# Hybrid attention encoder on 8 cores: uneven dealing of the gate products over the steps of differential attention, and an earlier load for the sliding-window stage

## The chip, the cores and the metric

One Trainium2 chip, all 8 of its NeuronCores. Each core has TensorE (PE), VectorE (DVE), ScalarE (ACT), GpSimd (POOL) and SyncE (SP, which here only issues DMAs); they run side by side and wait for each other through semaphores. The time of a run is the device time of the slowest core, in microseconds (us), lower is better.

## The reference, cut to what matters

One layer, D_MODEL = 1024, over a sequence of 2048 tokens (cores 0 to 5) and one of 512 (cores 6 and 7). Three attention branches read one projection, are gated, projected and merged:

```python
h = rms_norm(x, norm_g[l])
p = jnp.einsum('btd,dc->btc', h, w_in[l])
(qa, ka, va, za, qb, kb, vb, zb, qc, kc, vc, zc, ga, gb, gc) = jnp.split(p, SPLIT_POINTS, axis=-1)
oa = diff_attention(qa, ka, va.reshape(B, T, H_A, 2 * HEAD_DIM), lam, lam_init, subln_g_a[l])
ob = neighbourhood_attention(qb, kb, vb.reshape(B, T, H_B, HEAD_DIM), rpb_b[l])
oc = sliding_window_attention(qc, kc, vc.reshape(B, T, KV_C, HEAD_DIM), sink_c[l])
ya = jnp.einsum('btw,wd->btd', oa * jax.nn.silu(za), w_proj_a[l])      # yb, yc alike
m = jax.nn.sigmoid(ga) * ya + jax.nn.sigmoid(gb) * yb + jax.nn.sigmoid(gc) * yc
x = x + jnp.einsum('btd,de->bte', m, w_out[l])
```

In differential attention a head has two maps over all keys, `a = p[:, :, 0] - lam * p[:, :, 1]`, each the softmax of its scores plus a distance term.

## The kernel before, in words

Each core owns 3 tiles of 128 query tokens (`OWN`) and runs six stages: values, queries and keys, attention A (differential, 4 heads, tiles named `aa_`), grid attention (8 heads, `gw_`), sliding attention (8 heads, `sw_`), merge (`mrg_`). A stage ends where its `Block` ends: every engine gathers at a barrier, GpSimd too, before the next stage's first instruction.

The projections that give the gates (`z`, `g`) are cut into **jobs**. A job is one 128-column block: 24 matmuls of 128x384 ("products": 8 slices of the contraction by 3, since each fp32 operand is split in a high and a low part). Jobs 0 to 6 are dealt between the attention matmuls of stage A, 7 to 10 in the grid stage, 11 to 21 in the sliding stage. The weights of job j pass through a ring of three buffers: a DMA of 512 KB (`load_w`, L995, from `in_w_mrg` into `keep_x1`, `keep_w_raw2` or `keep_x0`), ACT's copy to the high part (`high_w`, L1005), POOL's subtraction for the low part (`low_w`, L1012). The job's first product waits for `low_w`. When its last product is done, ACT copies the sum out (`take_gate`, L881) and makes the high part of job j+3, which waits until that job's DMA has landed. Each engine runs its instructions in order, so whatever stands behind such a wait waits too.

**Stage A** has 12 units (head by own tile) and 15 steps. In step s PE does, four times over ("quarters"): a score block of unit s (L922, L923: four 128x512 matmuls), some products (L1023), a quarter of the output matmuls of unit s-3 (`apply`, L945), four transposes of unit s-2 (`turn_maps`, L934). DVE adds the distance to each score block and takes the maximum (`scores_of`, L821); ACT exponentiates each map (L864); POOL scales map 0 (L803, after DVE's reciprocal L854); DVE combines the two maps (`combine`: L834, the 128x1 product L836, the large multiply-add L839), between its second and third score block of the next unit. A score block waits until the one before last is masked; so the first score block of a step waits for DVE's third block of the step before, which stands behind `combine`. ACT's order in a step is: output of an older unit (L877), exponent of map 1 of the unit before, two copies of transposed maps (L872), exponent of map 0, two copies, then the weights' work.

The list `begun` says ahead of which unit POOL makes the low part of which job. SP issues in order the operands of the heads (`load_map`, L705 and L709), the distances (`aa_dist`), the values (`aa_v`) and the first weights. `share_out` deals the jobs by weights per piece: before, 3 products in each quarter of steps 0 to 13 and none in step 14.

**Sliding stage.** 24 units and 28 steps; PE alternates about 9.4 products with the scores of a unit (L1218, L1219), then transposes (L1230) and output matmuls (L1242). SP loads at its start, in this order: keys and queries of head 0, the distances `slide_dist`, the values, the other heads.

Of the kernel before, what the change touches and what calls it, by code (L numbers as in the profile page):

```python
# [723 lines left out]
def stage_attend_a(nc, t, const, h, ring, gates, jobs, near, near_in, maps, ahead, o):  # L724
# [15 lines left out]

    assert len(jobs) * PRODUCTS % (4 * (steps - 1)) == 0 and (steps - 1) % len(jobs) == 0
    pieces = share_out(jobs, [1] * 4 * (steps - 1) + [0] * 4)
    ending = [ending_jobs(pieces[4 * n:4 * n + 4]) for n in range(steps)]

    begun = [[], [1], [2]] + [[j + 3 for j in ending[n]] for n in range(2, steps)]
    begun[2] += [j + 3 for n in range(2) for j in ending[n]]
    with ExitStack() as ctx:
# [112 lines left out]
        def _(act):  # L860
# [190 lines left out]
def stage_attend_window(nc, t, const, tag, h, ring, gates, jobs, o, n_kv, k_name, q_tile, v_name, see, keys, table, sink, first_weight,  # L1051
                        space, ahead=None):

# [219 lines left out]

def stage_attend_grid(nc, t, const, h, ring, gates, jobs, near, bias_in, space_r, first_in, o):

    w, slots = SEE_B * P, len(bias_in)
    with ExitStack() as ctx:
# [12 lines left out]
        table = {"load": load, "before": before, "of": lambda u: bias[u % slots], "scale": lambda a: 1.0}  # L1290
        stage_attend_window(nc, t, const, "gw", h, ring, gates, jobs, o, H_B, "k_b", 4, "v_b", SEE_B, KEYS_B, table, False, 81, space_r, first_in)


def stage_attend_slide(nc, t, const, h, ring, gates, jobs, space_r, o):

    w = SEE_C * P
    with ExitStack() as ctx:
        pool = Pool(nc, ctx, "slide", const["sems"])
        dist = pool.sb("dist", [P, OWN, w])
        dist_in = pool.sem("dist_in")  # L1300

# [4 lines left out]
        def load(sp, u, masked):
            if u == 0:
                sp.dma_start(dist[:], t["dist_c"]).then_inc(dist_in, 16)

        table = {"load": load,  # L1310
                 "before": before, "of": lambda u: dist[:, u % OWN, :], "scale": slope_c}
        stage_attend_window(nc, t, const, "sw", h, ring, gates, jobs, o, KV_C, "k_c", 8, "v_c", SEE_C, KEYS_C, table, True, 1, space_r)

# [227 lines left out]
def build_program(nc, t):  # L1541
# [10 lines left out]
    with ExitStack() as ctx:  # L1552
# [69 lines left out]
        place = lambda j: z[Z_EARLY + j] if j < N_ZJ else g[j - N_ZJ]  # L1622
        stage_attend_grid(nc, t, const, h, ring, place, range(GRID_FROM, SLIDE_FROM), near, bias_in, space_r, first_in, o_b)
# [2 lines left out]
        stage_attend_slide(nc, t, const, h, ring, place, range(SLIDE_FROM, MERGE_FROM), space_r, o_c)
# [137 lines left out]
```

## Time and profile before

| | |
|---|---|
| median of 3 runs | 877.98 us (877.8 to 878.57) |
| the profiled execution's own time | 878.98 us |
| its span, slowest core (core 1) | 877.2 us |
| spans of the eight cores | 863.4 to 877.2 us |
| PE busy | 814.1 us, 93% of the span |
| DVE, ACT, POOL busy | 482.4, 414.7, 304.8 us |

The span is from the first to the last instruction of a core; the execution's own time is 1.8 us longer. All rows below are of core 1 unless they say otherwise. A busy time is the time in which an engine had an instruction in work; matmuls overlap, so their pace is the distance between two starts, not the length of one.

### The profile page before, as it was taken

Reading aid. Unit: us, or ns where it says so; the run is one execution under the profiler, and the core shown is the slowest. Engines: PE = TensorE matmul, PEld = TensorE weight load, DVE = VectorE, ACT = ScalarE, POOL = GpSimd, SP = SyncE. Lnnn points to the kernel's source line nnn. Section 1 sums busy time; section 2 is a strip of 40 time slices with the busy share of each in tenths; the row PEclk is TensorE's granted clock in tenths of the full one; section 3 lists DMA queues with packets and bytes.
Section 4 is the critical chain, followed back from the end, with each engine's and each line's share of the span. In section 5 each row is a group of like instructions: output and inputs, shape, how many; then the busy total and the mean of one; then the engine's idle time right before and its main releaser. Section 6 shows DMA issues by size and latency. Waiting matters only on the chain. (4 is left out here: it accounts for less than half of the span.)

```text
span 877.2 us, 13169 instructions; the slowest of 8 cores (863.4 to 877.2 us)
## 1 busy us (share of the span) xinstructions
PE 814.1 (93%) x4906; PEld 766.5 (87%) x4906; DVE 482.4 (55%) x896; ACT 414.7 (47%) x794; POOL 304.8 (35%) x170
## 2 busy tenths in 40 slices
PE   5999999899999999997799999898989999999986
PEld 3788789899999999996688888888979998899986
DVE  3555522127877889972776666034515663936721
ACT  4543331034444455543566656255546667673320
POOL 4100041124344356462643444130013332557661
PEclk9999999999999999998899999999999999999998
DMA  6453334124364364569967270299838222324543
GB/s 194 118 166 120 109 96 153 45 73 124 121 166 119 125 166 147 178 182 269 251 151 186 72 194 25 78 258 248 210 102 212 72 73 73 99 82 125 152 147 117
DMA packets 64945, 122.72 MB, mean 140 GB/s; under 512 B 7281, under 2 KB 40305, under 8 KB 63474
## 3 DMA queue, kind: packets, MB, share of 16 engines
q1 hardware_dynamic: 61570, 109.82, 45.3%
q10 hardware_dynamic: 3312, 12.06, 4.6%
q8 instruction: 40, 0.66, 0.3%
q14 instruction: 23, 0.19, 0.1%
HBM read 96.49 MB, written 25.36 MB: 139 GB/s over the span
## 5 line engine op out<-in xcount | busy, mean ns | idle before, releaser
L1012 POOL TENSOR_TENSOR keep_turns<-keep_x,keep_turns 128x1024 fp32r<-128x1024 f32 (+1 forms) x43 | 90.0, 2094 | 162.1 <-ACT keep_turns L1005 162.1
L664 DVE RECIPROCAL qk_qk<-qk_qk 128x384 f32<-128x384 f32 (+3 forms) x47 | 113.4, 2413 | 24.9 <-ACT qk_qk L621 24.9
L502 POOL TENSOR_TENSOR early_lo<-keep_x,early_hi 128x1024 fp32r<-128x1024 f32 x25 | 60.0, 2400 | 79.6 <-ACT early_hi L498 79.6
L587 POOL TENSOR_TENSOR qk_qk_lo<-qk_qk,qk_qk_hi 128x384 fp32r<-128x384 f32 (+3 forms) x47 | 46.1, 980 | 80.0 <-ACT qk_qk_hi L629 80.0
L692 PE MATMUL qk_acc<-keep_turns,early_hi 128*128 128x416 f32 (+2 forms) x208 | 68.1, 327 | 3.7 <-PEq L135 3.7
L803 POOL TENSOR_TENSOR aa_prob<-aa_prob,aa_stat 128x2048 f32<-128x2048 f32 x12 | 43.2, 3601 | 76.9 <-DVE aa_stat L854 76.9
L692 PE MATMUL qk_acc<-keep_q_hi,early_hi 128*128 128x384 f32 x200 | 67.1, 336 | 2.0 <-POOL early_lo L502 1.1
L693 PE MATMUL qk_acc<-early_kv_lo,early_hi 128*128 128x416 f32 (+2 forms) x208 | 68.0, 327 | 0.0
L694 PE MATMUL qk_acc<-keep_turns,early_lo 128*128 128x416 f32 (+2 forms) x208 | 68.0, 327 | 0.0
L693 PE MATMUL qk_acc<-keep_q_lo,early_hi 128*128 128x384 f32 x200 | 66.9, 334 | 0.0
L694 PE MATMUL qk_acc<-keep_q_hi,early_lo 128*128 128x384 f32 x200 | 66.9, 334 | 0.0
L422 PE MATMUL val_pair<-early_hi,keep_turns 128*128 128x512 f32 (+1 forms) x152 | 59.4, 390 | 2.9 <-POOL early_lo L308 1.5
L611 ACT ACTIVATE keep_z_early<-qk_acc 128x384 f32<-128x384 f32 (+3 forms) x47 | 22.2, 473 | 78.5 <-PE qk_acc L694 72.1
L424 PE MATMUL val_pair<-early_hi,early_kv_lo 128*128 128x512 f32 (+1 forms) x152 | 57.7, 380 | 0.0
L423 PE MATMUL val_pair<-early_lo,keep_turns 128*128 128x512 f32 (+1 forms) x152 | 57.7, 380 | 0.0
L1012 POOL TENSOR_TENSOR keep_turns<-keep_w_raw,keep_turns 128x1024 fp32r<-128x1024 f32 (+1 forms) x21 | 42.0, 2002 | 44.7 <-ACT keep_turns L1005 44.7
L1005 ACT ACTIVATE keep_turns<-keep_x 128x1024 fp32r<-128x1024 f32 (+1 forms) x43 | 38.7, 899 | 39.4 <-PE mrg_acc L1023 28.6
L308 POOL TENSOR_TENSOR early_lo<-val_w_raw,early_hi 128x640 fp32r<-128x640 f32 (+1 forms) x12 | 18.4, 1542 | 110.4 <-ACT early_hi L266 110.4
L945 PE MATMUL aa_o_ps<-aa_turned,aa_v 128*128 128x128 f32 x384 | 50.6, 276 | 4.7 <-ACT keep_o_a L877 4.7
L945 PEld LDWEIGHTS aa_o_ps<-aa_turned,aa_v 128*128 128x128 f32 x384 | 48.6, 191 | 6.7 <-issue 6.0
L872 ACT ACTIVATE aa_turned<-aa_turn 128x512 f32<-128x512 f32 x48 | 28.6, 599 | 50.9 <-PE aa_turn L934 50.6
L922 PE MATMUL aa_score<-keep_turns 128*128 128x512 f32 x96 | 43.5, 453 | 9.8 <-PEq L526 5.6
(195 smaller groups left out, 2237.1 us busy)
## 6 DMA issues: line engine op xcount, KB each, us to landing
keep_x<-in_w_qk SPq DMA_DIRECT2D x25, 512.0 KB, 5.8
keep_turns<-q SPq DMA_DIRECT2D x96, 96.0 KB, 7.0
keep_turns<-k_a SPq DMA_DIRECT2D x16, 512.0 KB, 8.1
keep_x<-in_w_mrg ACTq DMA_DIRECT2D x15, 512.0 KB, 3.4
keep_x<-in_x SPq DMA_DIRECT2D x12, 512.0 KB, 3.9
keep_x<-in_w_mrg SPq DMA_DIRECT2D x12, 512.0 KB, 3.8
keep_near<-in_bias_b SPq DMA_DIRECT2D x15, 320.0 KB, 9.9
v_a<-val_v_out SPq DMA_DIRECT2D x16, 256.0 KB, 2.6
```

What stands on the lines that cost most here:

```text
L422: pe.matmul(out, hi[:, k, cols], w_hi[:, k, w], start=(k == 0), stop=False)
L423: pe.matmul(out, hi[:, k, cols], w_lo[:, k, w], start=False, stop=False)
L424: last = pe.matmul(out, lo[:, k, cols], w_hi[:, k, w], start=False, stop=(k == KD - 1))
L502: pool_e.tensor_tensor(w_lo[n % n_w], w_raw[n % 2], w_hi[n % n_w].bitcast(F32), ALU.subtract).then_inc(w_low, 1)
L587: pool_e.tensor_tensor(qk_lo[m % 2][:, 0:w], qk[m % 2][:, 0:w], qk_hi[m % 2][:, 0:w].bitcast(F32), ALU.subtract).then_inc(lo_ready, 1)
L664: dve.reciprocal(r[:, 0:w], r[:, 0:w]).then_inc(inv_ready, 1)
L692: pe.matmul(out, w_hi[s][:, k, :], hi[:, k, cols], start=(k == 0), stop=False)
L693: pe.matmul(out, w_hi[s][:, k, :], lo[:, k, cols], start=False, stop=False)
L694: last = pe.matmul(out, w_lo[s][:, k, :], hi[:, k, cols], start=False, stop=(k == KD - 1))
L922: pe.matmul(score[n % 2][:, b:b + 512], q_hi[s][:, rows], k[s][:, cols], start=True, stop=False)
L945: last = pe.matmul(o_ps[:], v[u // OWN % 2][:, m, :], turned[u % 2][:, m, :], start=(m == 0), stop=(m == KEYS_A - 1))
L1012: pool_e.tensor_tensor(w_lo[j % n][:, 0:ks, :], raw[j % n][:, 0:ks, :], w_hi[j % n][:, 0:ks, :].bitcast(F32), ALU.subtract).then_inc(w_low, 1)
```

## The change

Two edits in stage A, one between the grid and the sliding stage. (1) The products are dealt as 6 a quarter in steps 0 to 2 (one whole job in each), and 2 a quarter in steps 3 to 14. (2) The weights' work follows: SP loads w1 and w2 ahead of the first distance and w3 ahead of the second; ACT makes the high parts of jobs 1 and 2 in step 0; POOL's `begun` is one unit earlier. (3) The keys and queries of the sliding stage's head 0 and its distances get buffers of their own and are loaded by SP at the end of its grid-stage queue.

```diff
-    pieces = share_out(jobs, [1] * 4 * (steps - 1) + [0] * 4)
+    shares = [6] * 12 + [2] * (4 * steps - 12)
+    assert sum(shares) == len(jobs) * PRODUCTS
+    pieces = share_out(jobs, shares)
     ending = [ending_jobs(pieces[4 * n:4 * n + 4]) for n in range(steps)]
-    begun = [[], [1], [2]] + [[j + 3 for j in ending[n]] for n in range(2, steps)]
-    begun[2] += [j + 3 for n in range(2) for j in ending[n]]
+    begun = [[1], [2]] + [[] for n in range(steps - 1)]
+    for n in range(steps):
+        begun[n + 1] += [j + 3 for j in ending[n]]
...
-                        load_w(sp, c + 1)
+                        load_w(sp, 2 * c + 1)
+                        if c == 0:
+                            load_w(sp, 2)
                         sp.dma_start(dist[c + 1], t["dist_a"][:, c + 1, :]).then_inc(dist_in[c + 1], 16)
...
-                if a == 0:
-                    load_w(sp, 3)
...
-                if step < 2:
-                    high_w(act, step + 1)
+                if step == 0:
+                    high_w(act, 1)
+                    high_w(act, 2)
                 if step == 1:
                     load_w(act, 4)
...
+        if first:
+            k[0], q_hi[0], q_lo[0] = first
...
-            if not ahead:
-                load_one(0)
...
+            if after:
+                after(sp)
...
+        slide_first = (keep.sb("slide_k", [P, KEYS_C * P], F32R)[:], keep.sb("slide_q_hi", [P, TQ], F32R)[:],
+                       keep.sb("slide_q_lo", [P, TQ], F32R)[:])
+        slide_dist = keep.sb("slide_dist", [P, OWN, SEE_C * P])
+        slide_in, slide_dist_in = keep.sem("slide_in"), keep.sem("slide_dist_in")
+        def load_slide(sp):
+            load_head(sp, t, "k_c", 0, 0, (8, 0), slide_first[1], slide_first[2], slide_first[0], slide_in)
+            sp.dma_start(slide_dist[:], t["dist_c"]).then_inc(slide_dist_in, 16)
```

ACT's queue at the start of stage A, before (L864 exponents, L1005 high parts, L995 weight DMAs, L881 copies of a finished job, L872 copies of transposed maps):

```order
L864 ACTIVATE aa_prob00,aa_stat0<-aa_prob00,aa_stat0 128x2048
L1005 ACTIVATE keep_turns<-keep_x1 128x1024
L864 ACTIVATE aa_prob10,aa_stat0<-aa_prob10,aa_stat0 128x2048
L864 ACTIVATE aa_prob01,aa_stat1<-aa_prob01,aa_stat1 128x2048
L1005 ACTIVATE keep_turns<-keep_w_raw2 128x1024
L995 DMA keep_x1<-in_w_mrg 128x1024
L881 ACTIVATE keep_z4<-aa_acc 128x384
L1005 ACTIVATE keep_turns<-keep_x0 128x1024
L864 ACTIVATE aa_prob10,aa_stat1<-aa_prob10,aa_stat1 128x2048
```

And now (the lines are 2 to 3 further down: L866, L1008, L998, L883):

```order
L866 ACTIVATE aa_prob00,aa_stat0<-aa_prob00,aa_stat0 128x2048
L1008 ACTIVATE keep_turns<-keep_x1 128x1024
L1008 ACTIVATE keep_turns<-keep_w_raw2 128x1024
L883 ACTIVATE keep_z4<-aa_acc 128x384
L1008 ACTIVATE keep_turns<-keep_x0 128x1024
L866 ACTIVATE aa_prob10,aa_stat0<-aa_prob10,aa_stat0 128x2048
L866 ACTIVATE aa_prob01,aa_stat1<-aa_prob01,aa_stat1 128x2048
L998 DMA keep_x1<-in_w_mrg 128x1024
L998 DMA keep_w_raw2<-in_w_mrg 128x1024
L883 ACTIVATE keep_z5<-aa_acc 128x384
L1008 ACTIVATE keep_turns<-keep_x1 128x1024
L866 ACTIVATE aa_prob10,aa_stat1<-aa_prob10,aa_stat1 128x2048
```

The high parts of w2 and w3 now stand ahead of the exponent of unit 0's map 1, and the high part of w4 (the second from `keep_x1`) ahead of the exponent of unit 1's map 1.

POOL's queue at the same place, before:

```order
L803 TENSOR_TENSOR aa_prob00<-aa_prob00,aa_stat0 128x2048
L1012 TENSOR_TENSOR keep_turns<-keep_x1,keep_turns 128x1024
L803 TENSOR_TENSOR aa_prob01<-aa_prob01,aa_stat1 128x2048
L1012 TENSOR_TENSOR keep_turns<-keep_w_raw2,keep_turns 128x1024
L1012 TENSOR_TENSOR keep_turns<-keep_x0,keep_turns 128x1024
L803 TENSOR_TENSOR aa_prob02<-aa_prob02,aa_stat0 128x2048
```

And now:

```order
L1015 TENSOR_TENSOR keep_turns<-keep_x1,keep_turns 128x1024
L805 TENSOR_TENSOR aa_prob00<-aa_prob00,aa_stat0 128x2048
L1015 TENSOR_TENSOR keep_turns<-keep_w_raw2,keep_turns 128x1024
L1015 TENSOR_TENSOR keep_turns<-keep_x0,keep_turns 128x1024
L805 TENSOR_TENSOR aa_prob01<-aa_prob01,aa_stat1 128x2048
L1015 TENSOR_TENSOR keep_turns<-keep_x1,keep_turns 128x1024
L805 TENSOR_TENSOR aa_prob02<-aa_prob02,aa_stat0 128x2048
```

Each low part (L1012, now L1015) has moved up by one unit, so two of them now follow unit 0's scaling.

ACT's queue at the end of stage A, from the last four copies of transposed maps to the barrier, before:

```order
L872 ACTIVATE aa_turned1<-aa_turn1 128x512
L881 ACTIVATE keep_z10<-aa_acc 128x384
L1005 ACTIVATE keep_turns<-keep_x0 128x1024
L877 ACTIVATE keep_o_a<-aa_o_ps 128x128
L995 DMA keep_w_raw2<-in_w_mrg 128x1024
L877 ACTIVATE keep_o_a<-aa_o_ps 128x128
L747 UNCONDITIONAL_BRANCH
```

And now:

```order
L874 ACTIVATE aa_turned1<-aa_turn1 128x512
L879 ACTIVATE keep_o_a<-aa_o_ps 128x128
L883 ACTIVATE keep_z10<-aa_acc 128x384
L1008 ACTIVATE keep_turns<-keep_x0 128x1024
L879 ACTIVATE keep_o_a<-aa_o_ps 128x128
L998 DMA keep_w_raw2<-in_w_mrg 128x1024
L749 UNCONDITIONAL_BRANCH
```

The copy of job 6's sum and the high part of w9 (from `keep_x0`) have moved from step 13 to step 14, behind the output copy of unit 10.

## Rows read from the trace of the kernel before

**Rows 1.** Spans of two cores (span, mean granted TensorE clock).

```profile
core 1: 877.2 us, clock 0.985
...
core 4: 872.9 us, clock 0.981
```

**Rows 2.** Windows: length, busy PE, PEld, DVE, ACT, POOL; clock, DMA share, GB/s.

```profile
405.89:437.37 31.48, 24.94 (x101) 20.69 (x101) 21.42 (x49) 16.30 (x18) 14.28 (x5) 0.83 1.02 272
437.37:559.56 122.19, 118.09 (x805) 108.14 (x804) 75.20 (x168) 71.77 (x102) 47.96 (x15) 1.00 0.47 119
559.56:566.32 6.76, 3.81 (x33) 3.68 (x33) 0.00 (x0) 2.37 (x5) 2.35 (x1) 1.00 0.26 80
```

**Rows 3.** Timeline of PE, steps 0 and 2: start, length, instruction, [idle before].

```profile
413.38 0.40 PE L922 MATMUL aa_score<-keep_turns 128*128 128x512 f32 x1
...
414.31 0.34 PE L1023 MATMUL aa_acc<-keep_q_hi,keep_turns 128*128 128x384 f32 x1
414.49 0.35 PE L1023 MATMUL aa_acc<-keep_q_lo,keep_turns 128*128 128x384 f32 x1
...
424.30 0.79 PE L922 MATMUL aa_score<-keep_turns 128*128 128x512 f32 x1 [3.50 <-DVE aa_stat L821]
...
426.17 0.52 PE L1023 MATMUL aa_acc<-keep_q_hi,keep_turns 128*128 128x384 f32 x1
```

**Rows 4.** Timeline of POOL in stage A.

```profile
418.02 2.41 POOL L1012 TENSOR_TENSOR keep_turns<-keep_x,keep_turns 128x1024 fp32r<-128x1024 f32 x1
...
459.35 3.60 POOL L803 TENSOR_TENSOR aa_prob<-aa_prob,aa_stat 128x2048 f32<-128x2048 f32 x1 [6.01 <-DVE aa_stat L854]
470.47 3.60 POOL L803 TENSOR_TENSOR aa_prob<-aa_prob,aa_stat 128x2048 f32<-128x2048 f32 x1 [7.53 <-DVE aa_stat L854]
...
482.65 3.60 POOL L803 TENSOR_TENSOR aa_prob<-aa_prob,aa_stat 128x2048 f32<-128x2048 f32 x1 [6.01 <-DVE aa_stat L854]
```

**Rows 5.** Timeline of DVE, combining unit 0, then a score block.

```profile
418.95 1.49 DVE L836 TENSOR_TENSOR aa_stat<-aa_stat,keep_neg_lam 128x1 f32<-128x1 f32 x1
420.48 2.35 DVE L839 SCALAR_TENSOR_TENSOR aa_prob<-aa_prob,aa_stat 128x2048 f32<-128x2048 f32 x1
...
423.01 1.22 DVE L821 CUSTOM_DVE_ANT_0 aa_prob<-aa_score,aa_dist 128x1024 f32<-128x1024 f32 x1
```

**Rows 6.** Timeline of ACT: first exponent, and the high part of w3.

```profile
412.09 2.01 ACT L864 ACTIVATE aa_prob<-aa_prob,aa_stat 128x2048 f32<-128x2048 f32 x1 [4.96 <-DVE aa_stat L828]
...
429.92 1.06 ACT L1005 ACTIVATE keep_turns<-keep_x 128x1024 fp32r<-128x1024 f32 x1 [7.61 <-DMA keep_x<-in_w_mrg]
```

**Rows 7.** DMA issues of w1, w2, w3 (at 405.86, 406.70, 408.12), w4 (420.46): us to landing.

```profile
keep_x<-in_w_mrg SPq DMA_DIRECT2D x1, 512.0 KB, 7.1
...
keep_w_raw<-in_w_mrg SPq DMA_DIRECT2D x1, 512.0 KB, 11.2
...
keep_x<-in_w_mrg SPq DMA_DIRECT2D x1, 512.0 KB, 21.8
...
keep_x<-in_w_mrg ACTq DMA_DIRECT2D x1, 512.0 KB, 6.0
```

**Rows 8.** The same DMA of w4 on core 3.

```profile
keep_x<-in_w_mrg ACTq DMA_DIRECT2D x1, 512.0 KB, 13.4
```

**Rows 9.** Timeline of ACT and PE, end of stage A.

```profile
560.46 1.06 ACT L1005 ACTIVATE keep_turns<-keep_x 128x1024 fp32r<-128x1024 f32 x1
...
561.83 3.81 PE L945 MATMUL aa_o_ps<-aa_turned,aa_v 128*128 128x128 f32 x32 [2.27 <-ACT keep_o_a L877]
```

**Rows 10.** Timeline of POOL and PE, sliding stage to merge.

```profile
733.83 2.35 POOL L1012 TENSOR_TENSOR keep_turns<-keep_x,keep_turns 128x1024 fp32r<-128x1024 f32 x1 [3.79 <-ACT keep_turns L1005]
...
736.32 0.41 PE L1023 MATMUL mrg_acc<-keep_q_hi,keep_turns 128*128 128x384 f32 x1 [1.30 <-PEq L1073]
```

**Rows 11.** Timeline of PE, sliding stage: scores of units 0 and 2.

```profile
655.21 0.44 PE L1218 MATMUL sw_score<-keep_turns 128*128 128x384 f32 x1 [2.64 <-DMA keep_turns<-q]
...
661.85 0.42 PE L1218 MATMUL sw_score<-keep_turns 128*128 128x384 f32 x1
```

More of the change, by code:

```diff
@@ L1051, in stage_attend_window @@
 def stage_attend_window(nc, t, const, tag, h, ring, gates, jobs, o, n_kv, k_name, q_tile, v_name, see, keys, table, sink, first_weight,
-                        space, ahead=None):
+                        space, ahead, first=None, after=None):
     units = H_B * OWN
@@ L1087, in stage_attend_window @@
         acc = [pool.ps(f"acc{s}", [P, TQ]) for s in range(n_acc)]
-        head_in, v_in = ([ahead] if ahead else [pool.sem("head_in")]) + pool.sems("head_in", H_B - 1), pool.sems("v_in", n_v)
+        head_in, v_in = [ahead] + pool.sems("head_in", H_B - 1), pool.sems("v_in", n_v)
         scored, masked, max_ready = pool.sem("scored"), pool.sem("masked"), pool.sem("max_ready")
@@ L1271, in load_bias, with stage_attend_grid @@
     sp.dma_start(bias[slot], t["bias_b"][u]).then_inc(bias_in[slot], 16)
-def stage_attend_grid(nc, t, const, h, ring, gates, jobs, near, bias_in, space_r, first_in, o):
+def stage_attend_grid(nc, t, const, h, ring, gates, jobs, near, bias_in, space_r, first_in, after, o):
     w, slots = SEE_B * P, len(bias_in)
@@ L1290, in stage_attend_grid, with stage_attend_slide @@
         table = {"load": load, "before": before, "of": lambda u: bias[u % slots], "scale": lambda a: 1.0}
-        stage_attend_window(nc, t, const, "gw", h, ring, gates, jobs, o, H_B, "k_b", 4, "v_b", SEE_B, KEYS_B, table, False, 81, space_r, first_in)
-def stage_attend_slide(nc, t, const, h, ring, gates, jobs, space_r, o):
-    w = SEE_C * P
+        stage_attend_window(nc, t, const, "gw", h, ring, gates, jobs, o, H_B, "k_b", 4, "v_b", SEE_B, KEYS_B, table, False, 81, space_r, first_in,
+                            None, after)
+def stage_attend_slide(nc, t, const, h, ring, gates, jobs, space_r, dist, dist_in, first, first_in, o):
     with ExitStack() as ctx:
-        pool = Pool(nc, ctx, "slide", const["sems"])
-        dist = pool.sb("dist", [P, OWN, w])
-        dist_in = pool.sem("dist_in")
         def before(dve, u):
@@ L1304, in before @@
                 dve.wait_ge(dist_in, 16)
[L1306 to L1310, printed above, removed]
+        table = {"load": lambda sp, u, masked: None,
                  "before": before, "of": lambda u: dist[:, u % OWN, :], "scale": slope_c}
-        stage_attend_window(nc, t, const, "sw", h, ring, gates, jobs, o, KV_C, "k_c", 8, "v_c", SEE_C, KEYS_C, table, True, 1, space_r)
+        stage_attend_window(nc, t, const, "sw", h, ring, gates, jobs, o, KV_C, "k_c", 8, "v_c", SEE_C, KEYS_C, table, True, 1, space_r,
+                            first_in, first)
 def stage_merge(nc, t, const, h, ring, z, g, o, space, space_r, keep):
@@ L1622, in build_program @@
         place = lambda j: z[Z_EARLY + j] if j < N_ZJ else g[j - N_ZJ]
[L1623 removed]
+        slide_first = (keep.sb("slide_k", [P, KEYS_C * P], F32R)[:], keep.sb("slide_q_hi", [P, TQ], F32R)[:],
[5 more added lines that the diff above has]
+            sp.dma_start(slide_dist[:], t["dist_c"]).then_inc(slide_dist_in, 16)
+        stage_attend_grid(nc, t, const, h, ring, place, range(GRID_FROM, SLIDE_FROM), near, bias_in, space_r, first_in,
+                          load_slide, o_b)
         g += gate_tiles("g", range(SLIDE_FROM - N_ZJ, N_G))
         o_c = keep.sb("o_c", [P, H_C // 2, TQ])
[L1626 removed]
+        stage_attend_slide(nc, t, const, h, ring, place, range(SLIDE_FROM, MERGE_FROM), space_r,
+                           slide_dist, slide_dist_in, slide_first, slide_in, o_c)
         stage_merge(nc, t, const, h, ring, z, g, (o_a, o_b, o_c), near, space_r, keep)
```

1 line of the change is left out of this document (removed).

## The prediction

> **What bounds the kernel now.** I read the spans of the cores first: core 1 is the slowest, 4.3 us ahead of core 4 [rows 1], so the sum is made for core 1. Then the windows of stage A [rows 2], which hold three regimes. Steps 3 to 13 (437.37 to 559.56) have PE busy 118.09 of 122.19 us at a granted clock of 1.00, DVE only 75.20: PE bounds, and an instruction taken from PE is time. Steps 0 to 2 (405.89 to 437.37, 31.48 us) have PE busy 24.94 at a clock of 0.83, with the DMA engines at a share of 1.02 and 272 GB/s: there PE waits, mostly for DVE's masks (3.50 us once), and DMA is full. The last 6.76 us, step 14 to the grid stage's first matmul, have PE busy 3.81. In the sliding stage PE waits 2.64 us for its first head, and the second unit after stands at 661.85, 6.64 us later [rows 11].
>
> **The change, part by part.** All times "after S" count from 405.89, PE's first score.
>
> *Products out of steps 3 to 13.* Each of 11 steps loses 4 products. Their pace at full clock is 0.18 us (414.31 to 414.49) [rows 3], by the finer spacing of a whole run 0.175. 44 x 0.175 = 7.7 us. DVE, busy 75.20 of 122.19 us [rows 2], has room to go 6% faster, so I let PE stay the bound. Where a job ends, the next step is longer: POOL's scalings are 11.12 apart, then 12.18 (459.35, 470.47, 482.65) [rows 4], so a handover costs 1.06. Before there are five after step 3 (4, 6, 8, 10, 12), now four (3, 6, 9, 12), each 0.18 dearer since one product fewer covers the wait: 5.3 - 5.0 = 0.3. Together **-8.0 us**.
>
> *Steps 0 to 2.* They gain 36 products, 6.3 us of PE at full clock. Step 0: some of them run at the lower clock (0.83 is the mean of the window), whose score block takes 1.87 (424.30 to 426.17) against 0.93 (413.38 to 414.31) [rows 3]. PE's first 4.5 us went at that level; score blocks and 24 products then end about 10.1 after S. The first exponent starts at 6.6 (6.2 before [rows 6]) and ends at 8.7; ACT then makes high w1 (landed at 7.1 [rows 7]) to 9.8, high w2 to 10.8, copies the gate to 11.3, and now stands before w3. w1, the first distance and w2 were in at 12.0 (406.70 + 11.2) [rows 7]; w3 is the next 512 KB at 272 GB/s [rows 2], 1.9 us: 13.9. High w3 to 15.0, exponent of map 1 to 17.1, where before it ran right behind. POOL: low w1 to 12.2, scaling to 15.8, low w2 to 18.2, low w3 to 20.6 (3.60 and 2.41 each [rows 4]).
>
> DVE reaches L836 at 17.4. In the trace this 128x1 product took 1.49 us and ended at 420.44, with POOL's low part at 418.02 + 2.41 = 420.43 [rows 4, 5]. So it waits for POOL's instruction: until 18.2, or, if the next low part gets in between, 20.6. With 2.35 for L839 and 1.22 for the mask [rows 5], step 2's first score block starts at 22.1 or 24.4; before it was 18.4. The Trainium skill (SBUF — State Buffer, SBUF: two separate sides) calls the port pair of DVE and GpSimd an exclusive lock, held for the whole instruction when DVE has two SBUF inputs; by that L839 too waits for 20.6, which is my upper value, and the lower one would be excluded.
>
> Step 2 itself is 4 x (0.93 + 6 x 0.175 + 0.35 for transposes) = 9.3 us, plus 2.3 for a start at the lower clock after the wait: PE is through at 33.7 or 36.0.
>
> ACT has a second stop: high w4 before the exponent of unit 1's map 1. w4 can only be issued behind unit 1's first exponent, about 19.3. Its landing took 6.0 us on core 1 and 13.4 on core 3 [rows 7, 8]: 25.3 to 32.7. Then 1.06 high part [rows 6], 2.41 low part [rows 4], which again holds L836, 2.35 and 1.22 [rows 5], 0.4 between them: 7.4. Step 3 starts at 32.7 to 40.1 by this chain. I take a landing of 8.8, between the ends and nearer core 1's own: 35.5. Against PE's 33.7 to 36.0 and 31.5 before: **+4.0 us**, bounds +2.2 (PE alone) and +8.6.
>
> The queue rule of the Trainium skill (DMA: Bandwidth & Descriptors, Queues, rings and completion order) is that an engine alternates packet by packet between the queues that have work. By that w4 would get half the rate and land sooner than any row shows; it is a rival below.
>
> The operands of head 1 (due at step 3) came behind w3, and still do; what is new in the queues is w5, 512 KB or 1.9 us at 272 GB/s [rows 2]. I cost it at nothing because step 3 is later anyway; with step 3 on time it would be up to 1.9.
>
> *The end of stage A.* Before, step 14 waits 2.27 us, since ACT copies job 6's sum and makes high w9 (560.46, 1.06) ahead of the output copy [rows 9]. Now nothing ends in step 13, so PE applies 1.05 after it instead of 2.27. Sixteen applies, 3.8 us [rows 9], and six products 1.05 bring PE to +5.9. But job 6 now ends at +4.95; copy 0.5, high w9 1.0, POOL's low w9 2.35: +8.95. The barrier waits for POOL: at the end of the sliding stage its low part ended at 733.83 + 2.35 = 736.18 and PE, idle for 1.30, began at 736.32 [rows 10]. So the grid stage starts at +9.1 where it was +6.76 [rows 2]: **+2.3 us**. Bounds: -0.9 if the barrier did not wait for POOL or ACT, +2.8 if ACT is 0.5 late.
>
> *The sliding stage.* Head 0 and the distances are now issued behind the last bias of the grid stage, some units ahead of its end. The score of unit 0 stands at 652.57 (655.21 - 2.64 [rows 11]). Two slots of 9.4 products (1.65 each), two pairs of score matmuls (0.45) and the transposes 0.25 put unit 2's at 657.0 instead of 661.85: **-4.8 us**. The part above 2.64 is the lower clock after the wait and the late distances. Bounds: -2.6 (the wait alone) and -4.8. The values and later heads now stand first in SP's queue, so nothing is late next; exponent 0 (behind gate and high part, 1.5 us) is ready when the transposes come.
>
> *Sum* for core 1: -8.0 + 4.0 + 2.3 - 4.8 = -6.5. The profiled execution has 878.98 (span 877.2); that gives 872.5, and since it stands 1.0 above the median of the runs shown, **871.5 us**. Every core gets the same edits, and the next one is 4.3 behind, so core 1 stays the slowest.
>
> **The rivals.**
> - *w4 lands fast, and the clock holds*: half of 272 GB/s carries 512 KB in 3.9 us, so step 3 is bound by PE at 33.7, +2.2 or less. Against it: none of the landings read was that short. 869.7, down to 867.5 if the DVE chain also shortens. The alternation rule of the Trainium skill (same section as above) speaks for it.
> - *w4 or w3 lands late* (13 us, as on core 3 [rows 8]): step 3 at 40, +8.6: 876.1; about 874.5 in the middle.
> - *Slower than before*: the same place, ACT standing before high w4, with the exponent, the combining and PE behind it. The other terms leave 10.5 us, so it decides once step 3 is later than 31.5 + 10.5 + 1.8 (for a slowdown that can be told) = 43.8, a landing of 17 us after issue. With 1.02 of DMA share and a 1 MB value load in the other queue this can be; w3 took 21.8 in a clogged queue [rows 7]. 881 us.
> - *The sliding part does nothing beyond the wait, or not even that* (another head or the values late): 873.7 to 876.3.
>
> **How the numbers follow.** My forecast (869.8 to 873.5, ramp +2.5 to +6) has 0.57; fast w4 0.15 (867.5 to 869.8); late w4 0.14 (873.5 to 877); no sliding gain 0.08 (873.7 to 876.3); slower 0.06. Range 867 to 876.2: it leaves out 0.06 slower, some 0.03 of the late case, 0.02 of no sliding gain and 0.03 below 867. A difference of 0.2% (1.8 us) is about what measurement can tell here. Faster by more: 0.57 + 0.15 + 0.10 + 0.05 = 0.87; within: 0.07; slower: 0.06.
>
> **What would show it.** Right: steps 3 to 11 about 10.4 us apart where no job ends, every third 11.7; step 3's first score at 34 to 38 after S, with ACT idle before the high parts of w3 and w4; L836 above 0.5 us at units 0 and 1; the grid stage's first matmul 9 us after step 13 and behind POOL; no DMA wait before the sliding stage's first score, and its clock at 1.00. Wrong: a wait of PE for head operands at step 3, or DVE bound in steps 3 to 11; then the first term shrinks.

## The result, and the profile after

The changed kernel is faster: 869.14 us as the median of its runs, and a ratio of 0.9883 to the kernel before, 95% interval 0.9858 to 0.9907. At 879 us that is 10.3 us less (8.2 to 12.5); 871.5 was predicted, 6.5 us less. In some executions some cores run for a time at a lower granted clock and need longer: the ratios leave these executions out, and in the profiles of slide_only and combine_first, which show it, the means in the table below are over the six and the four other cores. The profiled execution took 868.94 us with a span of 867.2, and its slowest core is no longer core 1 but core 5. Two rows of the spans (span, mean granted TensorE clock):

```profile
core 1: 864.1 us, clock 0.981
...
core 5: 867.2 us, clock 0.988
```

I therefore read core 5, and give means over the eight cores wherever kernels are compared. S is again the core's first score of stage A, 403.60 here. Windows of core 5, columns as in [rows 2]: steps 0 to 2, steps 3 to 13, step 14 to the grid stage, the sliding stage's first units.

```profile
403.60:438.15 34.55, 29.01 (x137) 25.44 (x137) 22.98 (x49) 17.96 (x20) 17.04 (x7) 0.91 0.96 260
438.15:551.28 113.13, 109.29 (x763) 100.50 (x762) 74.36 (x168) 70.03 (x100) 44.97 (x14) 1.00 0.51 124
551.28:558.44 7.16, 5.46 (x43) 5.00 (x42) 0.00 (x0) 2.37 (x5) 0.45 (x1) 1.00 0.02 4
643.07:650.50 7.43, 7.43 (x45) 7.41 (x45) 2.00 (x9) 2.65 (x7) 1.13 (x1) 1.00 0.59 150
```

Against [rows 2] the ramp went from 31.48 to 34.55 us, steps 3 to 13 from 122.19 to 113.13, the end from 6.76 to 7.16: 5.6 us less between these two cores, 5.2 on the mean core. Where the ramp waits is in the timelines of PE, DVE, POOL and ACT, one after the other:

```profile
403.60 0.77 PE L925 MATMUL aa_score<-keep_turns 128*128 128x512 f32 x1 [4.63 <-PEq L526]
415.18 0.41 PE L1026 MATMUL aa_acc<-keep_q_hi,keep_turns 128*128 128x384 f32 x1 [0.98 <-POOL keep_turns L1015]
426.92 0.80 PE L925 MATMUL aa_score<-keep_turns 128*128 128x512 f32 x1 [4.55 <-DVE aa_stat L823]
```

```profile
417.43 1.22 DVE L823 CUSTOM_DVE_ANT_0 aa_prob<-aa_score,aa_dist 128x1024 f32<-128x1024 f32 x1 [1.69 <-issue]
...
420.39 0.60 DVE L838 TENSOR_TENSOR aa_stat<-aa_stat,keep_neg_lam 128x1 f32<-128x1 f32 x1
421.02 4.43 DVE L841 SCALAR_TENSOR_TENSOR aa_prob<-aa_prob,aa_stat 128x2048 f32<-128x2048 f32 x1
```

```profile
414.99 3.61 POOL L805 TENSOR_TENSOR aa_prob<-aa_prob,aa_stat 128x2048 f32<-128x2048 f32 x1
418.54 2.43 POOL L1015 TENSOR_TENSOR keep_turns<-keep_w_raw,keep_turns 128x1024 fp32r<-128x1024 f32 x1
420.90 2.41 POOL L1015 TENSOR_TENSOR keep_turns<-keep_x,keep_turns 128x1024 fp32r<-128x1024 f32 x1
```

```profile
417.11 1.06 ACT L1008 ACTIVATE keep_turns<-keep_x 128x1024 fp32r<-128x1024 f32 x1 [3.22 <-DMA keep_x<-in_w_mrg]
418.08 1.99 ACT L866 ACTIVATE aa_prob<-aa_prob,aa_stat 128x2048 f32<-128x2048 f32 x1
418.89 0.38 ACTq L998 DMA_DIRECT2D keep_x<-in_w_mrg  x1
...
426.90 1.06 ACT L1008 ACTIVATE keep_turns<-keep_x 128x1024 fp32r<-128x1024 f32 x1 [4.01 <-DMA keep_x<-in_w_mrg]
428.32 2.00 ACT L866 ACTIVATE aa_prob<-aa_prob,aa_stat 128x2048 f32<-128x2048 f32 x1 [0.35 <-DVE aa_stat L830]
```

PE waits 4.55 us for the mask behind DVE's combining of unit 0. The 128x1 product (now L838) ends at 420.99, with POOL's low part of w2 (418.54 + 2.43 = 420.97). At 420.90 POOL has begun the low part of w3, and the large multiply-add (L841), 2.35 us in [rows 5], takes 4.43: it ends 2.14 us after that low part does (423.31). The mask at 417.43, whose one input is a score in PSUM, ran its 1.22 us beside POOL's scaling. ACT waits 4.01 us for w4, but the exponent behind it then waits 0.35 for DVE: that stop hides behind the other.

The end of stage A: PE, ACT and POOL.

```profile
552.47 1.13 PE L948 MATMUL aa_o_ps<-aa_turned,aa_v 128*128 128x128 f32 x8 [0.59 <-ACT keep_o_a L879]
...
558.44 0.41 PE L1026 MATMUL gw_acc<-keep_q_hi,keep_turns 128*128 128x384 f32 x1 [1.11 <-PEq L749]
```

```profile
556.48 0.49 ACT L883 ACTIVATE keep_z<-aa_acc 128x384 f32<-128x384 f32 x1 [4.15 <-PE aa_acc L1026]
556.86 1.05 ACT L1008 ACTIVATE keep_turns<-keep_x 128x1024 fp32r<-128x1024 f32 x1
...
557.81 0.27 ACT L879 ACTIVATE keep_o_a<-aa_o_ps 128x128 f32<-128x128 f32 x1
```

```profile
557.99 2.38 POOL L1015 TENSOR_TENSOR keep_turns<-keep_x,keep_turns 128x1024 fp32r<-128x1024 f32 x1 [18.17 <-ACT keep_turns L1008]
```

The grid stage starts at 558.44, 0.36 us after ACT's last copy (558.08), while POOL works until 560.37. And the scores of the sliding stage's units 0 and 2, against [rows 11]: no wait, 4.23 us apart instead of 6.64, at a clock of 1.00 (last window above).

```profile
646.27 0.33 PE L1223 MATMUL sw_score<-keep_slide_k,keep_slide_q_hi 128*128 128x384 f32 x1
...
650.50 0.42 PE L1223 MATMUL sw_score<-keep_slide_k,keep_slide_q_hi 128*128 128x384 f32 x1
```

### The profile page after: what moved, and what is told of

It reads as the page before. It is cut to its first block and busy times, and to the rows that moved or that the text cites. A ratio compares the mean times of both kernels' runs of the same rounds, so it can differ in the third digit from the quotient of the medians.

```text
span 867.2 us, 13169 instructions; the slowest of 8 cores (857.0 to 867.2 us)
## 1 busy us (share of the span) xinstructions
PE 809.7 (93%) x4906; PEld 764.9 (88%) x4906; DVE 483.6 (56%) x896; ACT 414.3 (48%) x794; POOL 304.6 (35%) x170
## 5 line engine op out<-in xcount | busy, mean ns | idle before, releaser
L1015 POOL TENSOR_TENSOR keep_turns<-keep_x,keep_turns 128x1024 fp32r<-128x1024 f32 (+1 forms) x43 | 90.0, 2096 | 169.4 <-ACT keep_turns L1008 169.4
L587 POOL TENSOR_TENSOR qk_qk_lo<-qk_qk,qk_qk_hi 128x384 fp32r<-128x384 f32 (+3 forms) x47 | 46.2, 982 | 78.7 <-ACT qk_qk_hi L629 78.7
L1008 ACT ACTIVATE keep_turns<-keep_x 128x1024 fp32r<-128x1024 f32 (+1 forms) x43 | 38.6, 897 | 39.9 <-PE mrg_acc L1026 30.3
L1015 POOL TENSOR_TENSOR keep_turns<-keep_w_raw,keep_turns 128x1024 fp32r<-128x1024 f32 (+1 forms) x21 | 42.1, 2005 | 40.9 <-ACT keep_turns L1008 40.9
```

Source lines behind the costliest of these rows:

```text
L587: pool_e.tensor_tensor(qk_lo[m % 2][:, 0:w], qk[m % 2][:, 0:w], qk_hi[m % 2][:, 0:w].bitcast(F32), ALU.subtract).then_inc(lo_ready, 1)
L1015: pool_e.tensor_tensor(w_lo[j % n][:, 0:ks, :], raw[j % n][:, 0:ks, :], w_hi[j % n][:, 0:ks, :].bitcast(F32), ALU.subtract).then_inc(w_low, 1)
```

## The experiments

All kernels in one table, read from the PE timelines of all cores: step 3's first score after S, stage A from S to the grid stage's first product, then the two later stages from first product to first product; us, means over the cores.

| kernel | ratio to before (95%) | step 3 | stage A | grid | sliding |
|---|---|---|---|---|---|
| before | 1 | 30.7 | 160.9 | 79.3 | 86.4 |
| the change | 0.9883 (0.9858 to 0.9907) | 35.5 | 155.7 | 81.3 | 81.9 |
| stage_a_only | 0.9950 (0.9911 to 0.9989) | 35.9 | 156.1 | 79.6 | 86.3 |
| slide_only | 0.9938 (0.9905 to 0.9971) | 30.7 | 161.4 | 80.5 | 81.9 |
| high_late | 0.9890 (0.9846 to 0.9934) | 35.8 | 156.3 | 81.5 | 81.9 |
| low_late | 0.9905 (0.9866 to 0.9944) | 34.2 | 156.1 | 78.7 | 81.9 |
| tail_wait | 0.9908 (0.9861 to 0.9955) | 35.8 | 158.5 | 79.9 | 81.9 |
| none_in_last | 0.9872 (0.9772 to 0.9971) | 35.9 | 157.0 | 80.1 | 81.8 |
| dist_late | 0.9876 (0.9828 to 0.9924) | 35.6 | 155.8 | 80.3 | 81.9 |
| combine_first | 0.9873 (0.9806 to 0.9940) | 31.6 | 152.9 | 81.0 | 81.5 |
| no_handover | 0.9794 (0.9752 to 0.9836) | 31.8 | 148.6 | 79.3 | 81.5 |
| even_dealing | 0.9842 (0.9785 to 0.9899) | 30.0 | 153.3 | 79.5 | 81.6 |
| loads_later | 0.9766 (0.9708 to 0.9825) | 30.2 | 147.1 | 80.8 | 81.6 |
| bias_ahead | 0.9723 (0.9678 to 0.9768) | 29.7 | 146.6 | 79.4 | 81.6 |

The ratios' intervals overlap for most pairs, so verdicts on single steps rest on the stage columns, which repeat to about half a microsecond (the same stage A gives 155.7, 156.1 and 155.8 in the change, stage_a_only and dist_late), except for the grid's.

**The two parts apart.** The change's diff cut in two, each on the kernel before.

```diff
 stage_a_only:
+    shares = [6] * 12 + [2] * (4 * steps - 12)
+    begun = [[1], [2]] + [[] for n in range(steps - 1)]
...
 slide_only:
+            if after:
+                after(sp)
...
```

> The kernel before with the stage-A edits alone (shares, order of the weights' work), the sliding stage as it was. Theory from the trace of the changed kernel: stage A is 5.2 us shorter (mean over the cores 160.9 to 155.7), nothing is given back later: 5.2 us less than before, ratio 0.994. Theory of the prediction's terms (-8.0, +4.0, +2.3): 1.7 us less, ratio 0.998. Rival: the 2.0 us that the grid stage took more in the changed kernel's profile (81.3 against 79.3 on the mean core) come from this part: 3.2 us less, ratio 0.996.

> The kernel before with the early load of the sliding stage's first head and distances alone. Theory: the sliding stage is 4.4 us shorter on every core (86.3 to 81.9), its first score about 3 us after its first product, the grid stage stays at 79.3 on the mean core: ratio 0.995. Rival: the added loads lie in the end of the grid stage's queue and cost the 2.0 us there that the changed kernel's profile shows: 2.4 us less, ratio 0.997. Rival 2: the gain is only the wait of 2.64: ratio 0.997 with a sliding stage of 83.7.

They add up: 0.9950 and 0.9938 are 4.4 and 5.5 us, together 9.9 against 10.3. Each shortens its own stage as in the changed kernel (4.8 and 4.5 us), and the other stage not at all. The grid stage's 2.0 us show in neither part as a whole (0.3 and 1.2 more than before); in the kernels of the table that stage's mean lies anywhere between 78.7 and 81.5, one execution each (last section). That the early load costs the grid stage a fraction of a microsecond is not excluded.

**The distances.** The changed kernel, with only the head loaded ahead.

```diff
-            sp.dma_start(slide_dist[:], t["dist_c"]).then_inc(slide_dist_in, 16)
...
+        def load(sp, u, masked):
+            if u == 0:
+                sp.dma_start(dist[:], t["dist_c"]).then_inc(dist_in, 16)
```

> The changed kernel, where only the head of the sliding stage is loaded ahead and its distances are issued at the stage's start as before. The prediction put 2.6 us to the wait for the head and the 2.2 above it to the clock after that wait and to the late distances. If the distances matter, the first score stands at 3.2 us but unit 2's later than 7.44 and the stage takes 82.5 to 84.5; if the wait and the clock are all, it takes 81.9 like the changed kernel: ratio to before 0.988 to 0.990.

81.9 again, and unit 2's score 7.45 after the first product, as in the changed kernel: loading the distances ahead as well gains nothing more. In this run they are the first transfer of the stage and land 3.7 to 4.2 us after its first product, where 3.9 is when DVE asks for them. So the run does not show that late distances are free. What goes beyond the wait of 2.64 is first the clock behind it. Of the kernel before, core 1, from unit 0's score to unit 2's: 0.74 granted.

```profile
655.21:661.85 6.64, 6.14 (x27) 5.83 (x27) 1.77 (x10) 2.69 (x6) 2.39 (x1) 0.74 0.99 273
```

The second part is the distances, as the prediction had it. In the kernel before they stand behind head 0 in SP's queue and land 8.0 to 10.5 us after the first product; on every core the first mask starts 0.03 to 0.04 us after that. Core 6 of the kernel before kept a clock of 1.00 there. Its distances (issued at 643.21), its first mask and PE:

```profile
slide_dist<-in_dist_c SPq DMA_DIRECT2D x1, 576.0 KB, 5.7
```

```profile
648.89 0.61 DVE L1136 CUSTOM_DVE_ANT_0 sw_prob<-sw_score,slide_dist,keep_sink 128x384 f32<-128x384 f32 x1 [11.87 <-PE sw_score L1219]
```

```profile
650.69 0.55 PE L1230 MATMUL sw_turn<-keep_ident,sw_prob 128*128 128x128 f32 x3 [1.22 <-ACT sw_stat L1176]
```

PE waits 1.22 us for ACT's exponent of unit 0, which stands behind that mask, and unit 2's score comes 5.81 us after unit 0's instead of 4.24. On core 1 the same wait is 0.49; the rest of its 2.4 us is the clock.

**What holds steps 0 to 2.** Two kernels, each taking one suspect away: ACT's high parts moved behind the exponent of the unit before, or POOL's low parts of w3 and w4 one unit later.

```diff
 high_late:
                 if 1 <= step <= units:
                     exponent(step - 1, 1)
+                if 1 <= step <= 2:
+                    for j in ending[step - 1]:
+                        high_w(act, j + 3)
...
 low_late:
-        begun[n + 1] += [j + 3 for j in ending[n]]
+        begun[n + 1 + (n < 2)] += [j + 3 for j in ending[n]]
```

> The changed kernel, but ACT makes the high parts of w3 and w4 behind the exponent of the unit before instead of ahead of it. If ACT standing before the high part of w3 sets step 2 (its exponent of unit 0's map 1 is 4.5 us late), step 2's first score comes 2 to 4.5 us earlier and the kernel is as much faster: ratio to before 0.983 to 0.986. If it is POOL's two low parts behind unit 0's scaling that hold DVE's combining, nothing or up to 2.2 us is gained, since they still end at 17.4 and 19.8 after S: ratio 0.986 to 0.988.

> The changed kernel, but POOL makes the low parts of w3 and w4 one unit later, so only that of w2 stands behind unit 0's scaling. If DVE's large multiply-add (4.43 us there instead of 2.35) is held by the low part of w3, which got in between, it takes 2.35 us again and step 2's first score is at 21.0 after S instead of 23.3: 2.3 us less than the changed kernel, ratio to before 0.9857. If its length has another reason (the DMAs, or the exponent of map 1 being late), nothing changes: ratio 0.988.

high_late changes nothing: step 1 takes 14.0 us as in the changed kernel. On its core 1 unit 0's second exponent starts at 414.30, before the high part of w3, and the two combining instructions still end behind POOL's two low parts:

```profile
419.45 2.04 DVE L838 TENSOR_TENSOR aa_stat<-aa_stat,keep_neg_lam 128x1 f32<-128x1 f32 x1
421.52 4.42 DVE L841 SCALAR_TENSOR_TENSOR aa_prob<-aa_prob,aa_stat 128x2048 f32<-128x2048 f32 x1
```

low_late takes one low part out of the way, and step 1 falls from 14.0 to 12.0 us. On its core 3 the multiply-add is back at 2.35:

```profile
415.98 1.99 DVE L838 TENSOR_TENSOR aa_stat<-aa_stat,keep_neg_lam 128x1 f32<-128x1 f32 x1
418.00 2.35 DVE L841 SCALAR_TENSOR_TENSOR aa_prob<-aa_prob,aa_stat 128x2048 f32<-128x2048 f32 x1
```

Yet stage A gains nothing, against my expectation of 2.3. Step 2 became 12.4 us (11.6 in the changed kernel) and up to 13.6, because now ACT's other stop shows, before the high part of w4:

```profile
428.04 1.06 ACT L1008 ACTIVATE keep_turns<-keep_x 128x1024 fp32r<-128x1024 f32 x1 [8.13 <-DMA keep_x<-in_w_mrg]
429.01 1.99 ACT L866 ACTIVATE aa_prob<-aa_prob,aa_stat 128x2048 f32<-128x2048 f32 x1
```

and step 3 11.9 (10.8), since two low parts (w4, w5) now stand at unit 2's combining, where the multiply-add took 4.44 again. Step 3 starts 1.3 us earlier, step 3 itself gives 1.1 back, and on three cores the end of the stage takes 1.6 more (lower clock, as below).

**Both taken away.** combine_first has POOL wait for `mapped` before low parts of the first units, the low parts of w3 and w4 one unit later, and their high parts one step later, behind the exponents.

```diff
+                if 1 <= u <= 3:
+                    pool_e.wait_ge(mapped, u)
                 for j in begun[u]:
                     low_w(pool_e, j)
```

> The changed kernel with both causes at steps 0 to 2 taken away: POOL makes no low part of w2, w3, w4 until DVE has combined the unit before, the low parts of w3 and w4 come a unit later, and ACT makes the high parts of w3 and w4 a step later, behind the exponents. If the ramp is held by the port that DVE and POOL share and, once that is gone, by ACT standing before w4 (as the run with only the low parts later showed: step 1 12.0 instead of 14.06 us, but step 2 up to 13.6), then unit 0 is combined at 17.5 after S, step 2's first score is at 19 to 20 after S instead of 23.3, step 3's at 30 to 31.5 instead of 34.5 to 36.6, and stage A is 4 to 5 us shorter than in the changed kernel (155.7 to about 151.5), ratio to before 0.983. If DMA or PE's own work sets it, step 3 stays at 34.

On all eight cores the two combining instructions of unit 0 are free again. Core 3 (their lines are 2 further down):

```profile
420.62 0.16 DVE L840 TENSOR_TENSOR aa_stat<-aa_stat,keep_neg_lam 128x1 f32<-128x1 f32 x1
420.81 2.35 DVE L843 SCALAR_TENSOR_TENSOR aa_prob<-aa_prob,aa_stat 128x2048 f32<-128x2048 f32 x1
```

Step 1 takes 10.0 us, step 3 starts 3.9 us earlier, and stage A is 2.8 us shorter, less than the 4 to 5 I expected. Step 3 itself gives 0.4 back. The rest is lost at the end, where three of its cores take 35.6 us from step 11 to the grid stage instead of 34.0: their clock is lower for a time in step 12, behind waits of 1.07 and 0.58 us.

**The end of stage A.** tail_wait makes PE wait for what the prediction said the barrier waits for; none_in_last ends job 6 in step 13, as before the change.

```diff
 tail_wait:
+            pe.wait_ge(ring["w_low"], 10)
...
 none_in_last:
-    shares = [6] * 12 + [2] * (4 * steps - 12)
+    shares = [6] * 12 + [2] * 36 + [3] * 8 + [0] * 4
```

> The changed kernel, where TensorE's last instruction of stage A is a wait for POOL's low part of w9. The prediction held that the barrier waits for it anyway: then nothing changes. The changed kernel's trace says it doesn't (POOL's low part ran from 557.99 to 560.37 on the slowest core, the grid stage began at 558.44): then stage A is 2 to 2.4 us longer (155.7 to 157.9), the wait ahead of the grid stage's first product 3.3 us instead of 1.1, ratio to before 0.991.

> The changed kernel with no products in step 14 and 3 a quarter in steps 12 and 13, so job 6 ends in step 13 as before. By the prediction's third term (the end of stage A costs 2.3 us more with job 6 ending in step 14) this is 2.3 us faster than the changed kernel: stage A 153.4, ratio 0.9857. By the trace (before, ACT's copy of job 6 and the high part of w9 hold the output copy and PE 2.27 us; now 1.1 plus 1.1 at the barrier, of which part was there too) it is 0.5 to 1.5 us slower: stage A 156.2 to 157.2, ratio 0.989 to 0.990.

tail_wait: from step 11's first score to the grid stage 36.6 us on every core instead of 34.0. Its core 5, POOL and PE:

```profile
558.28 2.34 POOL L1016 TENSOR_TENSOR keep_turns<-keep_x,keep_turns 128x1024 fp32r<-128x1024 f32 x1 [18.17 <-ACT keep_turns L1009]
```

```profile
561.32 0.66 PE L1027 MATMUL gw_acc<-keep_q_hi,keep_turns 128*128 128x384 f32 x1 [3.70 <-PEq L749]
```

The barrier does not wait for the end of POOL's subtraction, or this wait would have cost nothing. none_in_last: the same stretch takes 34.9 us, 0.9 more than the change, with the 2.27 of [rows 9] back.

```profile
552.34 3.81 PE L948 MATMUL aa_o_ps<-aa_turned,aa_v 128*128 128x128 f32 x32 [2.27 <-ACT keep_o_a L879]
...
556.83 0.41 PE L1026 MATMUL gw_acc<-keep_q_hi,keep_turns 128*128 128x384 f32 x1 [0.68 <-PEq L749]
```

Products in the last step are thus right, by 0.9.

**A better order.** no_handover adds to combine_first that ACT copies a finished job's sum ahead of the last copy of a transposed map, and makes the next high part behind the output copy and the exponent. In the changed kernel the output copy stands behind the high part, and PE waits for it (core 5, step 6), after 0.14 us for the copy of the sum:

```profile
470.61 0.48 ACT L883 ACTIVATE keep_z<-aa_acc 128x384 f32<-128x384 f32 x1
470.98 1.06 ACT L1008 ACTIVATE keep_turns<-keep_x 128x1024 fp32r<-128x1024 f32 x1
471.93 0.28 ACT L879 ACTIVATE keep_o_a<-aa_o_ps 128x128 f32<-128x128 f32 x1
```

```profile
472.35 1.13 PE L948 MATMUL aa_o_ps<-aa_turned,aa_v 128*128 128x128 f32 x8 [0.58 <-ACT keep_o_a L879]
```

```diff
+                    take_turned(step - 2, range(half, groups - 1))
+                    for j in ending[step]:
+                        take_gate(j)
+                    take_turned(step - 2, range(groups - 1, groups))
...
+                if 3 <= step < steps:
+                    for j in ending[step - 1]:
+                        high_w(act, j + 3)
```

> The order of combine_first, and in steps 2 to 13 ACT copies a finished job's sum ahead of the last copy of a transposed map, and makes the next high part behind the next output copy and exponent. The two waits of PE at a handover (0.3 for the sum, 0.58 for the output copy, 1.23 us of step with what lies around them, three times from step 6 on) go: steps 6, 9 and 12 take 10.43 like the others, stage A 3.7 us less than combine_first, about 148, ratio to before 0.979. If something else makes those steps longer, they stay at 11.66.

Steps 6 and 9 went from 11.66 to 10.43, the stretch from step 11 on from 34.0 to 32.9, and stage A to 148.6. loads_later and even_dealing start from here:

```diff
 loads_later:
+    begun[2], begun[4], begun[5] = [3], [4], [5]
...
+                if 2 <= step < 6:
+                    load_w(act, step + 2)
...
 even_dealing:
+    shares = [3] * (4 * steps - 4) + [0] * 4
```

> The kernel no_handover, with the DMAs of w4 to w7 and the high and low parts of w4 and w5 one or two steps later (they are needed at steps 6 and 9), and the copy of job 1's sum ahead of them. no_handover's trace has PE wait 0.94 to 2.26 us for the queries of head 1 at step 3 and 0.75 for the copy of job 1 at step 2, behind a DMA issue that waits for POOL. If w4 and w5 take their share of the DMA engines from head 1's operands, both waits go or shrink, step 3's first score is at 30 to 30.5 after S instead of 31.8 and stage A at 147 to 147.5: ratio to before 0.977. If the operands are late by themselves, only 0.75 is gained.

> The kernel no_handover (its order of ACT's and POOL's work), but with the products dealt as before the change: 3 a quarter in steps 0 to 13, none in step 14. By the first term steps 3 to 13 are 0.7 us longer each (11.1 instead of 10.43), +7.7, and with the holds in the ramp gone steps 0 to 2 are PE's and lose at most 36 products, 6.3 us: step 3's first score at 25.5 to 28 after S instead of 31.8, stage A 149.5 to 152 against 148.6. So the uneven dealing itself is worth 1 to 3 us once the order is right; if the order was all, 0.

no_handover's PE waited at step 3 for queries (core 1):

```profile
433.93 0.50 PE L940 MATMUL aa_score<-keep_turns 128*128 128x512 f32 x1 [0.94 <-DMA keep_turns<-q]
```

In loads_later that wait is gone and step 2 takes 9.9 us on every core (11.8 before): 0.75 of it is the earlier copy of job 1's sum. The rest is the queries: on core 1 the last transfer of head 1's was issued 18.9 after S in no_handover and landed at 31.6, and in loads_later, without w4 and w5 beside it, it was issued at 19.8 and landed at 27.7. w4 and w5, not needed before steps 6 and 9, had taken DMA time from what was due. Steps 5 and 6 are 0.3 us longer each than in no_handover. even_dealing: stage A 153.3, so with the order mended the uneven dealing is worth 4.7 us, more than I expected. Step 3 starts only 1.8 us earlier than in no_handover, though the ramp of no_handover holds 36 products more, 6.3 us of PE at full clock. Without them PE waits: 3.0 to 4.5 us for DVE at step 2 of even_dealing.

**The grid stage.** bias_ahead is loads_later with all five bias buffers filled during stage A.

```diff
+        extra = [keep.sb(f"bias{s}", [P, SEE_B * P])[:] for s in range(BIAS_AHEAD, BIAS_AHEAD + 2)]
```

> The kernel loads_later, with all five bias buffers of the grid stage filled during stage A instead of three. The grid stage took 77.5 us on some cores and up to 85.8 on others in every kernel so far, the changed one included, and on the long ones DVE waits for biases (11.6 us in sum on the changed kernel's slowest core) while the DMA engines are full. If these late biases make it, two more loaded ahead (640 KB, some 2.5 us of DMA) shorten the long ones by 1 to 3 us: ratio to before 0.975. If it is the sum of the stage's traffic whatever the order, the mean stays at 79 to 81.

It is the fastest of all, with a ratio of 0.9723 against 0.9766 for loads_later, 3.8 us. The grid stage's mean is 79.4 against 80.8 and its longest core 81.8 against 84.2; DVE's waits for biases are 4.9 us on the mean core against 6.2. The intervals of the two ratios overlap and each profile is one execution, so that the biases brought the difference is likely, not shown.

## Why the prediction came out as it did

The time lies in the range and the direction was right, but stage A gave 5.2 us where the terms made 1.7. Between the two cores read, the three terms of stage A missed by 1.1, 0.9 and 1.9 us, all to the same side, so none covered another. That the time is in the range all the same is owed to the width of the range (867 to 876.2). By its own steps:

**Products out of steps 3 to 13** (-8.0). Measured -9.1 (122.19 to 113.13). The pace of 0.175 held: steps take 10.43 us, and 11.66 where a job changed. The mis-sized part is the handovers: four at 1.24 were charged, but the one at step 3 cost 0.4 (step 3 took 10.8), the others 1.23. PE stayed the bound, as said.

**Steps 0 to 2** (+4.0, step 3 at 35.5). Measured 34.55 on core 5, 34.6 to 36.4 over the cores, mean 35.5. Against the kernel before that is +3.1 between core 1 then and core 5 now, +3.3 on core 1 itself and +4.8 on the mean core (30.7 to 35.5). The sub-steps on core 5: high w3 done at 14.6 after S (15.0), second exponent done at 16.5 (17.1), step 2's first score at 23.3 (22.1 or 24.4). Of the two values it was the upper kind: after the small product POOL's next low part got in and held the large one as well. The Trainium skill (SBUF — State Buffer, SBUF: two separate sides) has DVE and GpSimd take their shared port pair as an exclusive lock for a whole instruction; L838 ending within 0.02 us of a low part, L841 lasting 4.43, and low_late's 2.35 agree with it. From 23.3, step 2 took 11.2, PE's own rate with a start at the lower clock: that is PE's branch of the prediction (33.7 to 36.0). The other branch, the chain of w4, gave the same number and was not the cause: on none of the eight cores does PE wait between step 2's first score and step 3's. w4 was issued at 15.3 after S, not 19.3 (the DMA's issue did not wait for unit 1's exponent ahead of it), landed 8.0 later (8.8; 7.7 to 12.4 over the cores), and its stop was covered. One link of that chain was wrong too: low w4 does not hold L838 at unit 1, which takes 0.16 to 0.28 there, against the sign "above 0.5 us at units 0 and 1". low_late shows that ACT's stop is real and next in line.

**The end of stage A** (+2.3): this step failed. "The barrier waits for POOL" was read from one coincidence in [rows 10]: POOL ended at 736.18 and PE began at 736.32. ACT's last copy of that stage, which is not among the rows, ended at 735.65, 0.67 before PE's start:

```profile
735.05 0.60 ACT L1202 ACTIVATE keep_o_c<-sw_score 128x512 f32<-128x512 f32 x1 [0.32 <-PE sw_score L1264]
```

Which engine came last at that place stays open. Ahead of the grid stage it is ACT by the rows: its last copy ends 0.36 us before PE's first product in the changed kernel, and as much on core 1 of the kernel before, where POOL had been done for 2.4 us and PE began at 566.32:

```profile
565.68 0.28 ACT L877 ACTIVATE keep_o_a<-aa_o_ps 128x128 f32<-128x128 f32 x1 [3.99 <-PE aa_o_ps L945]
```

The printed code said it too, of POOL: the stages' blocks are opened with `no_gpsimd_drain=True`. PE's part was right (predicted +5.9, measured 557.33 - 551.28 = +6.05), then the barrier took 1.11 instead of 0.68: 7.16 against 6.76, +0.4. tail_wait puts the missing wait in and costs 2.6.

Something was overlooked at this place also. On five of the eight cores of the kernel before, not on core 1, the 2.27 of wait in step 14 was followed by the lower clock. Core 0 of the kernel before:

```profile
556.54:564.90 8.36, 5.44 (x32) 5.28 (x33) 0.00 (x0) 2.37 (x5) 2.35 (x1) 0.80 0.20 65
```

8.36 us instead of 6.76. In the changed kernel's profile PE waits at most 0.59 there and no core shows it: another 1.6 on those cores, 1.0 of the mean core's 5.2. A sum made for one core can't contain it. That the shorter wait is the reason is not shown: combine_first, low_late and high_late have such a stretch in step 12 on three, three and one of their cores, behind waits of 1.07 and 0.58 us, and the changed kernel keeps a clock of 1.00 behind the same two waits.

**The sliding stage** (-4.8). Measured -4.5, and unit 2's score 4.4 earlier on the mean core; -5.2 for both on core 1, for which the sum was made. Its split holds: the wait, the clock behind it and the late distances. The sizes of the last two differ by core: 1.6 us beyond the wait on core 6 with 1.22 of it behind the distances, 2.4 us on core 1 with 0.49.

**The same core stays the slowest**: wrong. Core 1 had started stage A 5.5 us later in the one profile (405.89 against 400.40), and the grid stage takes 77.5 to 84.9 us on whichever core its biases come late. The stages' own changes, -5.2 and -4.5, make 9.7 us and the measured 10.3.

**The rivals.** The time falls just inside the band I had given to a fast w4 (867.5 to 869.8), not by its mechanism. No rival for the failed step had a chance of its own: the lower bound of -0.9 stood there as a number, without the question of which engine had really released PE.

## What to carry to other kernels

To learn what released a barrier, list the last instruction of every engine ahead of it, at more than one boundary, and read the block's options; one engine ending just before is not a cause. When a wait is covered by another, name it as the next bound: mending one of the two bought nothing of stage A here, both together 2.8 us. Before moving work, order what each engine does by when it is needed; that order was worth 8.6 us of stage A (155.7 to 147.1), half of it in the ramp (combine_first 2.8, loads_later 1.5) and half mostly where jobs change (no_handover 4.3), where the change had brought 5.2. A run that moves a transfer to the front of its queue does not show what it cost at the back.

## What the runs showed of the hardware

- The barrier let the next stage run while POOL still had 1.9 us of its subtraction to do (560.37 against 558.44).
- Two POOL subtractions back to back held two DVE instructions with two SBUF inputs in a row. At unit 0 of the changed kernel the 128x1 product lasted 0.60 to 2.03 us (0.16 in combine_first) and the multiply-add behind it 4.42 or 4.43 instead of 2.35, on all eight cores. With one subtraction there (the kernel before, low_late) the product was held and the multiply-add took 2.35.
- A wait of 2.3 to 2.6 us of PE was followed by a granted clock of 0.80 and 0.74 over the 8.4 and 6.6 us around or behind it; after a wait of the same 2.27 core 1 kept 1.00. In combine_first three cores fell behind waits of 1.07 and 0.58 us, and five did not.
- The length of the grid stage follows DVE's waits for biases. No such wait: 77.5 us (core 6 of the changed kernel). On its core 5, 84.6 us, with

```profile
DVE gw_o_rows L1160 <- DMA keep_near<-in_bias_b: 6.2, 3, 2.5
DVE gw_o_rows L1160 <- DMA grid_bias<-in_bias_b: 5.4, 3, 2.5
```

(us in total, times, longest). Core 1 has 11.3 us of such waits and takes 84.9, the five others have 5.2 to 6.9 and take 79.4 to 82.2. In the first 60 us of that stage the DMA engines' share is 1.00 on core 5. Which core is slowest changes from execution to execution.
